# Inverting 32x32 diagonal blocks on VectorE instead of 16x16 ones, with the filler reordered

**Profiler page.** One profiled execution on the slowest core, in us unless ns is written; L12 is line 12 of the kernel. 1 busy time (PEld: TensorE's weight loads), 2 busy tenths in 40 slices (PEclk: granted clock), 3 DMA queues, 4 the chain that ended last, 5 costly groups with the idle time before them and its releaser, 6 DMA issues.

```text
span 4455.0 us, 64966 instructions
## 1 busy us (share of the span) xinstructions
PE 4325.3 (97%) x25301; PEld 4034.0 (91%) x25301; DVE 3421.6 (77%) x4293; ACT 1322.9 (30%) x1746; POOL 1415.8 (32%) x872
## 2 busy tenths in 40 slices
PE   8999999999999999999889999999999999999997
PEld 8999999999998998899888989999989989989984
DVE  5788995444434330278978999999999999999998
ACT  4333333222222221322552232232222222222222
POOL 0010113222222333233433343343343343343332
PEclk8999999999999999999999999999999999999998
DMA  3222223222234342311489999999999999999998
GB/s 123 85 86 88 89 87 115 88 88 85 81 120 175 123 173 85 142 67 67 134 295 382 388 396 391 392 396 392 389 397 392 388 398 391 390 386 393 390 385 326
DMA packets 270777, 1086.53 MB, mean 244 GB/s; under 512 B 38256, under 2 KB 87728, under 8 KB 197040
## 3 DMA queue, kind: packets, MB, share of 16 engines
q0 software_dynamic: 74752, 538.99, 30.9%
q1 hardware_dynamic: 139824, 399.73, 25.2%
q10 hardware_dynamic: 55936, 144.00, 8.5%
HBM read 1016.77 MB, written 65.86 MB: 243 GB/s over the span
## 4 chain that ended last, share of the span: by engine, by line
PE 44%; DVE 2%; DMA 2%; issue 1%; ACT 1%; SPq 0%; POOL 0%; DVEq 0%; ACTq 0%
PE ps L2680 14%; PE ps L2716 7%; PE ps L2717 7%; PE ps L2718 7%; PE ps L2683 7%; DMA work<-in_peer_u,sel 1%; PE ps L2667 1%; DMA work<-in_peer_v,sel 1%; ACT work L2767 0%; DVE work L3005 0%; DMA keep<-in_u_units 0%; DVE keep L3025 0%; ACT work L2736 0%; DVE workr L2983 0%; SPq L2619 0%
## 5 line engine op out<-in xcount | busy, mean ns | idle before, releaser
L495 PE MATMUL ps<-xhi,hi 128*128 128x320 f32 x2560 | 771.2, 315 | 18.1 <-DVE arena L1348 8.7
L495 PE MATMUL ps<-xlo,hi 128*128 128x320 f32 x2560 | 760.7, 310 | 0.0
L2680 PE MATMUL ps<-xlo,whi 128*128 128x384 f32 x1984 | 665.7, 336 | 0.0
L2680 PE MATMUL ps<-xhi,whi 128*128 128x384 f32 x1984 | 664.5, 335 | 0.0
L3115 POOL DMA_INDIRECT work<-in_peer_u,sel x256 | 430.3, 1681 | 647.2 <-DVE hid L3005 621.3
L2716 PE MATMUL ps<-vhi,ahi 128*128 128x512 f32 x1488 | 588.5, 396 | 22.5 <-DVE workr L2983 22.1
L3115 POOL DMA_INDIRECT work<-in_peer_v,sel x256 | 393.0, 1535 | 675.2 <-DVE keep L3025 667.9
L3025 DVE SCALAR_TENSOR_TENSOR keep<-work,act_w,keep 128x2048 f32<-128x2048 f32 x256 | 600.1, 2344 | 8.7 <-DMA work<-in_peer_v,sel 8.1
L3005 DVE CUSTOM_DVE_ANT_0 work<-work,keep 128x2048 f32<-128x2048 f32 x256 | 584.6, 2285 | 20.1 <-DMA work<-in_peer_u,sel 19.1
L2717 PE MATMUL ps<-workr,ahi 128*128 128x512 f32 x1488 | 588.2, 395 | 0.0
L2718 PE MATMUL ps<-vhi,alo 128*128 128x512 f32 x1308 | 516.2, 395 | 0.0
(11 more groups left out here) (376 smaller groups left out, 7642.8 us busy)
## 6 DMA issues: line engine op xcount, KB each, us to landing
work<-in_v_units ACTq DMA_DIRECT2D x256, 512.0 KB, 7.9
keep<-in_w_first SPq DMA_DIRECT2D x160, 512.0 KB, 3.6
work<-in_u_units SPq DMA_DIRECT2D x120, 512.0 KB, 8.0
wraw<-in_u_units SPq DMA_DIRECT2D x120, 512.0 KB, 7.8
keep<-in_w_units SPq DMA_DIRECT2D x32, 1024.0 KB, 4.9
gates_dram<-work SPq DMA_DIRECT2D x8, 3072.0 KB, 11.6
gbuf<-gates_dram SPq DMA_DIRECT2D x30, 768.0 KB, 10.8
arena<-in_w_units SPq DMA_DIRECT2D x32, 512.0 KB, 3.9
```

The lines of the kernel that those rows point to most:

```text
L495: m = pe.matmul(out[:, o:o + HT], w[:, k, :], x[:, 8 * kh + k, c], start=kh == 0 and i == 0, stop=kh == 1 and i == 23)
L2680: pe.matmul(out, h3[:, k, :], (xlo if m % 2 else xhi)[:, 8 * half + k, :], start=half == 0 and m == 0, stop=False)
```

**Starting point.**

| what | value |
|---|---|
| time, median of 3 runs | 4455.91 us (4454.51 to 4465.52) |
| the profiled execution | 4456.63 us, span 4455.0 us |
| TensorE busy | 4325.3 us, 97% of the span |
| VectorE busy | 3421.6 us, 77% |
| GpSimd busy | 1415.8 us, 32% |
| filler and projection, hi weights with hi inputs | 2560 matmuls, 771.2 us busy, 18.1 us idle before them, of which 8.7 for VectorE at L1348 |

**Task.**

```python
# per head, in blocks of tokens
a_mat = jnp.where(strict, beta[..., :, None] * kk * decay, 0.0) + jnp.eye(chunk)
rhs = jnp.concatenate([beta[..., None] * v, (beta * gam)[..., None] * k], axis=-1)
sol = lax.linalg.triangular_solve(a_mat, rhs, left_side=True, lower=True)
...
def step(s, inp):
    delta = u_c - w_c @ s
    o = qg_c @ s + qk_c @ delta
    s = gl_c * s + kd_c.T @ delta
```

**Modification.** In prompt tiles VectorE inverts blocks of 32x32 (32 partitions, 31 steps), and TensorE does two levels. The tables through DRAM have 32 columns instead of 16. On TensorE the wait for the second mask product stands behind the filler, which there grows from 156 to 230 matmuls, and shrinks later in the tile. On ScalarE the packed table's store (`tri_out`) stands ahead of one weight conversion (`hi(4)`), and the inverse's store (`inv_out`) comes two conversions later. The tile of the streams keeps blocks of 16.

```diff
+TB, TOP_LEVELS = 32, 2
...
+        TOP = LEVELS - TOP_LEVELS
+        PER_ATL, PER_X, PER_TX, PER_T, PER_TT = 2 * TOP_LEVELS, 2 * TOP_LEVELS, 4 * TOP_LEVELS - 2, 2 * TOP_LEVELS, 2 * TOP_LEVELS + 2
...
+        def solving(streams):
+
+            b = NT if streams else TB
+            n = H * P // b
+            both = at(SLOT[6], 2 * b * b)[0:n, :].rearrange("p (a r) -> p a r", a=2)
+            sol, sol_t = (both[:, i, :].rearrange("p (r c) -> p r c", c=b) for i in range(2))
+            tri_b, sub_b = (at(SLOT[i], b, b)[0:n, :, :] for i in (3, 8))
...
# TensorE
+                gates(156 if streams else 230)
                 w(dd["at"], tot(2, 2))
-                gates(156)
...
-                gates(24)
+                gates(24 if streams else 14)
...
-                    gates(18)
+                    gates(12)
...
-                    gates(30)
+                    gates(24)
...
-                gates(30 if streams else 24)
+                gates(30 if streams else 18)
...
-                    gates(58)
+                    gates(50)
                     out_rows()
-                    gates(30)
+                    gates(26)
...
# ScalarE
                     hi(3)
+                    tri_out()
                     hi(4)
-                    tri_out()
                     tri_in()
                     s(1, 0)
                     s(1, 1)
                     hi(5)
+                    hi(6)
+                    s(2, 0)
+                    s(2, 1)
+                    hi(7)
                     inv_out()
                     inv_in()
-                    hi(6)
-                    s(2, 0)
+                    hi(8)
                     xc(0)
-                    s(2, 1)
-                    hi(7)
-                    xc(1)
-                    hi(8)
                     s(3, 0)
-                    xc(2)
                     s(3, 1)
                     hi(9)
+                    xc(1)
...
# VectorE
-                for j in range(NT - 1):
-                    n, m = NT - 1 - j, j + 1
-                    rows, known = TSOL[:, j + 1:, 0:m], TSOL[:, j:j + 1, 0:m]
-                    part = TSUB[:, j + 1:, 0:m]
-                    lk(v.tensor_tensor(part, TRI[:, j, j + 1:].unsqueeze(2).to_broadcast([H * NB, n, m]), known.to_broadcast([H * NB, n, m]), ALU.mult))
+                for j in range(nb - 1):
+                    n, m = nb - 1 - j, j + 1
+                    rows, known, part = sol[:, j + 1:, 0:m], sol[:, j:j + 1, 0:m], sub_b[:, j + 1:, 0:m]
+                    lk(v.tensor_tensor(part, tri_b[:, j, j + 1:].unsqueeze(2).to_broadcast([npart, n, m]), known.to_broadcast([npart, n, m]), ALU.mult))
                     lk(v.tensor_tensor(rows, rows, part, ALU.subtract))
```

More of the change, by code:

```diff
@@ L99, in build @@
             ("x1_spill", (P, TILES * D)), ("xg_spill", (P, GT, D)), ("gates_dram", (CHUNKS, P, TD // GTOK, ET * GTOK)),
-            ("tri_dram", (H, P, NT)), ("inv_dram", (2 * H, P, NT)))}
-        gates_T, qkv_dram, conv_dram, x1_spill, xg_spill, gates_dram, tri_dram, inv_dram = (
-            dram[n] for n in ("gates_T", "qkv_dram", "conv_dram", "x1_spill", "xg_spill", "gates_dram", "tri_dram", "inv_dram"))
+            ("tri_dram", (H, P, TB)), ("inv_dram", (2 * H, P, TB)), ("tri_dram_s", (H, P, NT)), ("inv_dram_s", (2 * H, P, NT)))}
+        gates_T, qkv_dram, conv_dram, x1_spill, xg_spill, gates_dram, tri_dram, inv_dram, tri_dram_s, inv_dram_s = (
+            dram[n] for n in ("gates_T", "qkv_dram", "conv_dram", "x1_spill", "xg_spill", "gates_dram", "tri_dram", "inv_dram", "tri_dram_s", "inv_dram_s"))
         first_sems = []
@@ L290, in build @@
         tri_st, tri_ld, inv_st, inv_ld = (sem(n) for n in ("tri_st", "tri_ld", "inv_st", "inv_ld"))
[L291 to L296, removed]
+        TOP = LEVELS - TOP_LEVELS
+        PER_ATL, PER_X, PER_TX, PER_T, PER_TT = 2 * TOP_LEVELS, 2 * TOP_LEVELS, 4 * TOP_LEVELS - 2, 2 * TOP_LEVELS, 2 * TOP_LEVELS + 2
+        assert 2 ** TOP == TB
+        def solving(streams):
[4 more added lines that the diff above has]
+            tri_b, sub_b = (at(SLOT[i], b, b)[0:n, :, :] for i in (3, 8))
+            packed = at(SLOT[6] + 2 * b * b, H, b) if streams else at(SLOT[7], H, b)
+            return b, n, both, sol, sol_t, tri_b, sub_b, packed, at(SLOT[3], H if streams else 2 * H, b),                 tri_dram_s if streams else tri_dram, inv_dram_s if streams else inv_dram, cst[:, BLK_S if streams else LEV0, :]
         dd_link_d = sem("dd_link_d")
@@ L637, in delta @@
                         for h in range(4 * g, 4 * g + 4):
-                            if l < 2:
+                            if l < TOP_LEVELS - 1:
                                 m = pe.matmul(ps[2][:, h * P:(h + 1) * P], ttb[:, h, :], xb[:, h, :], start=True, stop=True)
@@ L1001, in oroot @@
                     act.activation(smalld[:, 144:152], smalld[:, 136:144], ACT.Sqrt).then_inc(dd["oroot"], 1)
+                b, _, both, _, _, tri_b, _, packed, spread_in, to_tri, to_inv, _ = solving(streams)
                 def tri_out():
                     w(dd["packed"], tot(1, 1))
-                    act.dma_start(tri_dram.rearrange("h p c -> p h c"), packed).then_inc(tri_st, 16)
+                    act.dma_start(to_tri.rearrange("h p c -> p h c"), packed).then_inc(tri_st, 16)
                 def tri_in():
@@ L1011, in tri_in @@
                     w(tri_st, tot(16, 16))
-                    act.dma_start(TRI.rearrange("p r c -> p (r c)"), tri_dram.rearrange("h (b r) c -> (h b) (r c)", b=NB)).then_inc(tri_ld, 16)
+                    act.dma_start(tri_b.rearrange("p r c -> p (r c)"), to_tri.rearrange("h (b r) c -> (h b) (r c)", r=b)).then_inc(tri_ld, 16)
                 def inv_out():
                     w(dd["solved"], tot(1, 1))
-                    act.dma_start(inv_dram.rearrange("(a h) (b r) c -> (h b) a (r c)", a=2, b=NB), SOLVE[0:H * NB, 0:2, :]).then_inc(inv_st, 16)
+                    act.dma_start(to_inv.rearrange("(a h) (b r) c -> (h b) a (r c)", a=2, r=b), both).then_inc(inv_st, 16)
                 def inv_in():
                     w(inv_st, tot(16, 16))
-                    act.dma_start(spread_in[streams], inv_dram[H if streams else 0:, :, :].rearrange("g p c -> p g c")).then_inc(inv_ld, 16)
+                    act.dma_start(spread_in, to_inv[H if streams else 0:, :, :].rearrange("g p c -> p g c")).then_inc(inv_ld, 16)
                 gexp()
@@ L1319, in delta @@
                 tri = cst[:, TRI_S if streams else TRI_P, :]
+                nb, npart, _, sol, sol_t, tri_b, sub_b, packed, spread_in, _, _, blk = solving(streams)
                 gcur, bcur = smalld[:, 0:H], smalld[:, 8:8 + H]
@@ L1344, in delta @@
                 w(dd["at"], tot(2, 1))
-                lk(v.tensor_tensor(xb, atb, bm(cst[:, BLK_S, :]), ALU.mult))
-                v.tensor_reduce(packed, xb.rearrange("p h (b c) -> p h c b", b=NB), X, ALU.add).then_inc(dd["packed"], 1)
+                lk(v.tensor_tensor(xb, atb, bm(blk), ALU.mult))
+                v.tensor_reduce(packed, xb.rearrange("p h (b c) -> p h c b", c=nb), X, ALU.add).then_inc(dd["packed"], 1)
                 w(dd["qk"], tot(1, 1))
@@ L1354, in delta @@
                 lk(v.tensor_tensor(smalld[:, 128:136], bcur, smalld[:, 32:40], ALU.mult))
-                lk(v.memset(TSOL, 0.0))
-                lk(v.memset(TSOL.rearrange("p r c -> p (r c)")[:, 0:NT * NT:NT + 1], 1.0))
+                lk(v.memset(sol, 0.0))
+                lk(v.memset(sol.rearrange("p r c -> p (r c)")[:, 0:nb * nb:nb + 1], 1.0))
                 if not streams:
@@ L1361, in delta @@
                 w(tri_ld, tot(16, 16))
-                for j in range(NT - 1):
-                    n, m = NT - 1 - j, j + 1
-                    rows, known = TSOL[:, j + 1:, 0:m], TSOL[:, j:j + 1, 0:m]
-                    part = TSUB[:, j + 1:, 0:m]
-                    lk(v.tensor_tensor(part, TRI[:, j, j + 1:].unsqueeze(2).to_broadcast([H * NB, n, m]), known.to_broadcast([H * NB, n, m]), ALU.mult))
+                for j in range(nb - 1):
+                    n, m = nb - 1 - j, j + 1
+                    rows, known, part = sol[:, j + 1:, 0:m], sol[:, j:j + 1, 0:m], sub_b[:, j + 1:, 0:m]
+                    lk(v.tensor_tensor(part, tri_b[:, j, j + 1:].unsqueeze(2).to_broadcast([npart, n, m]), known.to_broadcast([npart, n, m]), ALU.mult))
                     lk(v.tensor_tensor(rows, rows, part, ALU.subtract))
-                v.tensor_copy(TSOLT, TSOL.rearrange("p r c -> p c r")).then_inc(dd["solved"], 1)
+                v.tensor_copy(sol_t, sol.rearrange("p r c -> p c r")).then_inc(dd["solved"], 1)
                 w(inv_ld, tot(16, 16))
                 def blocks(mat, side, g):
-                    src = spread_in[streams][:, side * H + 4 * g:side * H + 4 * g + 4, :]
-                    return v.tensor_tensor(mat[:, 4 * g:4 * g + 4, :].rearrange("p h (b c) -> p h b c", b=NB), src.unsqueeze(2).to_broadcast([P, 4, NB, NT]),
```

(8 more changed lines are left out.)

**Outcome.** New time over old: 1.0061, so slower.

The changed kernel takes 4482.57 us (median of 5 runs, 4477.6 to 4493.17), the kernel before 4455.91 us (4453.32 to 4465.52). The ratio is 1.0061, with a 95% interval of 1.0048 to 1.0075: slower by some 27 us. The profiled executions span 4481.0 us and 4455.0 us.

What follows compares the result with a forecast made beforehand. TensorE was taken to set the pace: about 11 us idle against 6.4 us gained loses 4.6 us a tile, 18 us in four tiles, plus a few for the clock, giving 4476 us, between 4456 and 4493 us.

Steps and rivals of the forecast that it cites:

- VectorE's solve: In prompt tiles: 62 operations instead of 30 on 10,912 elements a partition, 22.9 us unstalled instead of 9.2 us.
- GpSimd's subtractions: Beside VectorE's solve: subtractions of 2.42 us each, of which the longer solve meets three, 6.7 us of stall.
- a fixed cost of 0.186 us an operation: On VectorE: fixed cost per solve operation, derived from today's 9.2 us, its 2.2 us stall and 1.22 us per 1,024 elements.
- the solve start 9.7 us after the end of the mask product: On VectorE: with the table sent earlier, the solve starts near 915.1 and ends near 944.7.
- The trip back through DRAM: After the solve and a 1.2 us copy: the way out and back carries twice the bytes, 6.5 us instead of 5.74.
- the gap: On TensorE: filler ends at 942.4, first block product is ready near 953.3, so about 11 us idle a tile.
- TensorE's gain: Per prompt tile: one level removed, about 4.3 us, and the 2.06 us mask wait behind filler; 6.4 us together.
- the granted clock: On TensorE: a few more microseconds lost if the clock falls in a gap that long.
- The strongest case for a faster kernel: GpSimd's subtractions miss the solve, gap about 4.3 us, time near 4447 us; faster by over 0.3% had chance 0.11.

**Why the prediction came out right, and where its terms were off.**

The main cause of the slower time: the inversion of 32x32 blocks on VectorE became longer than the filler that TensorE has to cover it. The solve grew from 9.2 to 29.07 us a tile, and TensorE now stands idle for 12.15 us a tile on average in four tiles ahead of its first joining level, 48.6 us in all, where before it did not. With the last 15 of the solve's 31 steps left out the wait fell to 4.2 us in all and the kernel took 4430.77 us; with blocks of 16 put back and the reordering kept there was no wait at all, and it took 4439.7 us, 0.35% less than the kernel before.

The kernel was forecast at 4476 us, between 4456 and 4493 us, and took 4482.57 us.

- The forecast had VectorE's solve at 22.9 us unstalled, and held up three times by GpSimd's subtractions for 6.7 us more. It measured 29.07 us, with three operations of 2.5 us in it, which lost 6.4 us. With GpSimd writing zeros instead of subtracting, it measured 22.64 us and had no stall. So the sum was well sized: a fixed cost of 0.186 us an operation, and the 1.22 us that 1,024 elements take with that cost in it, which comes to some 1.04 ns an element. The Trainium skill, SBUF — State Buffer, section Who interferes with whom, says that a VectorE instruction with two SBUF inputs contends with a GpSimd instruction that reads SBUF, and in its section Summary: rules for kernel authors that the second one to issue blocks until the first finishes; the trace agrees, with 2.50 us for a product of 135 elements that starts 0.06 us after a GpSimd subtraction, where 135 elements take 0.29 us when free.
- The forecast had the solve start 9.7 us after the end of the mask product, since the packed table is sent sooner. This step failed. It starts 11.57 us after it (12.0 before): VectorE shows no wait for the table any more, but reaches the solve late itself, because the same collision holds a tiny product ahead of it for 2.13 us instead of 0.16 and a larger memset takes 0.91 us instead of 0.27. With GpSimd writing zeros it starts 8.36 us after the mask, 3.2 us sooner: 2.0 us are the tiny product, and 1.2 us a 128x1024 product right behind the mask, which takes 2.46 us in the kernels before and after and 1.23 us there. In the changed kernel the sooner store brought next to nothing.
- The trip back through DRAM with twice the bytes was put at 6.5 us. It takes 6.08 us, against 5.74 us before. In all the first block product came later than forecast, and the gap is 12.15 us a tile instead of 11.
- TensorE's gain was put at 6.4 us a tile. That is undersized: the reordering alone brought 3.0 us a tile instead of the 2.06 us of the wait that it removes, and the removed level 4.7 us instead of 4.3.
- For the granted clock the forecast allowed a few microseconds in all, without a sum. The clock fell to 0.50 in the gap. Keeping TensorE busy through the gap with 76 useless matmuls kept the clock at 1.00 and made the tile 2.33 us shorter, 9.3 us in four tiles. The Trainium skill, TensorE: Matmul & The Clock Gate, section HAM oscillation, tells of a kernel whose waits throttle the clock again and again, so that each next stretch starts at the lower one; the trace agrees, with the first 16 joining matmuls behind the gap at 3.41 us instead of 1.78 in each tile.

A tile by these numbers: 12.15 + 2.33 lost, 3.0 + 4.7 gained, 6.8 us net, where 7.37 us were measured; 0.6 us are not accounted for. The forecast had 4.6 us a tile plus the unsized sum for the clock, and came out 6.6 us below the measured time. That it came so close is in part luck: the gap was 1.2 us too short and the gain 1.3 us too small, which nearly cancel, and about 3.5 us came back outside the prompt tiles, which nothing in the forecast provides for.

The strongest case for a faster kernel was that GpSimd's subtractions fall clear of the solve's operations, with some 4447 us. That did not happen: in each of the four tiles three of them met the solve. Replacing all of them in the prompt tiles by writes of zeros gave 4432.53 us, less than that.

**What to carry to other kernels.**

Moving work from a saturated engine to a less busy one pays only while the saturated engine's wait for the other's chain, stalls included, costs less than the work saved: here 12.15 us of wait and 2.33 us of clock a tile stand against the 4.7 us of the level. Set the length of the chain beside the length of the work that covers it before trading a level of 4.7 us for 20 us of serial operations. When a long row of small two-input VectorE operations lies beside GpSimd subtractions, count each GpSimd instruction in its stretch at nearly its full length: here three of 2.4 to 2.7 us cost 2.1 to 2.2 us each. A part of a change can be the gain while the headline part is the loss: here the reordering alone was worth 15 us by the medians.

**What the runs showed of the hardware that was not expected.**

A product of 128x8 elements, 0.16 us when free, took 2.13 us when it met a GpSimd subtraction: in one tile the stalls cost 1.97 to 2.21 us whether the VectorE operation had 8 elements a partition or 255. A GpSimd memset of 128x1024 (0.95 us) held up no operation of the solve. And idle time on TensorE had a price beyond its length: running 76 matmuls whose results are thrown away made the tile 2.33 us shorter.
